# The order of score masks and swish gates on VectorE in a gated recurrence

**Trace summary.** The page is one execution under the profiler, slowest core; times in us unless marked ns, Lnnn a source line. Parts: engine busy times, 40 slices in busy tenths (PEclk is TensorE's granted clock), DMA queues, the critical chain, the costliest instruction groups (busy, mean ns, idle before and its releaser), DMA issues.

```text
span 1138.7 us, 11862 instructions
## 1 busy us (share of the span) xinstructions
PE 1041.7 (91%) x4714; PEld 543.9 (48%) x4714; DVE 462.4 (41%) x780; ACT 186.6 (16%) x487; POOL 97.6 (9%) x153
## 2 busy tenths in 40 slices
PE   6999999999999999999999999988876789987895
PEld 3577744555445446777657433332322233332331
DVE  4259734663764024004226763333222233322236
ACT  0147133434123101113101010000000000000001
POOL 1200001112005000000000010010000000000001
PEclk9999999999999999999999899999999899989997
DMA  8611140232232543202075899999999999999996
GB/s 259 240 55 38 56 153 0 69 122 84 75 111 90 197 148 148 74 31 118 1 292 209 327 384 429 427 427 427 425 426 427 428 425 427 426 426 428 421 411 228
DMA packets 56984, 281.51 MB, mean 247 GB/s; under 512 B 13333, under 2 KB 15253, under 8 KB 44130
## 3 DMA queue, kind: packets, MB, share of 16 engines
q1 hardware_dynamic: 44882, 262.57, 57.4%
q10 hardware_dynamic: 7152, 8.96, 2.2%
q0 software_dynamic: 4896, 9.23, 2.2%
HBM read 272.82 MB, written 22.81 MB: 260 GB/s over the span
## 4 chain that ended last, share of the span: by engine, by line
PE 73%; DMA 13%; DVE 5%; SPq 5%; issue 3%; another core or an unknown queue 1%; ACT 0%; DVEq 0%; POOL 0%; ACTq 0%; POOLq 0%
PE banks L520 24%; PE banks L508 14%; PE banks L923 12%; DMA arena<-in_exp_w_down_dram 10%; PE banks L913 7%; SPq L1167 4%; PE banks L524 3%; DMA arena<-expert_rows 2%; PE banks L775 2%; PE score_pair L749 2%; DVE arena L1758 1%; PE banks L880 1%; PE score_pair L574 1%; PE banks L608 1%; DMA arena<-in_w_in_dram 1%
## 5 line engine op out<-in xcount | busy, mean ns | idle before, releaser
L520 PE MATMUL banks<-arena 128*128 128x512 f32 x640 | 286.4, 601 | 2.5 <-DMA arena<-in_w_in_dram 1.8
L923 PE MATMUL banks<-arena 128*64 128x512 f32 x1024 | 236.1, 618 | 38.0 <-issue 36.1
L520 PEld LDWEIGHTS banks<-arena 128*128 128x128 f32 x640 | 119.9, 192 | 146.0 <-issue 144.1
L923 PEld LDWEIGHTS banks<-arena 128*64 128x64 f32 x1024 | 82.6, 142 | 187.8 <-issue 186.6
L508 PE MATMUL banks<-arena 128*128 128x288 f32 x640 | 156.1, 406 | 0.0
L913 PE MATMUL banks<-arena 128*64 128x512 f32 x512 | 117.7, 614 | 22.2 <-DMA arena<-in_exp_w_down_dram 12.8
L508 PEld LDWEIGHTS banks<-arena 128*128 128x128 f32 x640 | 121.4, 190 | 33.8 <-issue 0.4
L1373 ACT ACTIVATE arena<-banks 128x512 f32<-128x512 f32 (+6 forms) x135 | 61.6, 492 | 379.0 <-PE banks L520 115.1
L913 PEld LDWEIGHTS banks<-arena 128*64 128x64 f32 x512 | 37.8, 141 | 91.1 <-issue 76.4
L1596 ACT ACTIVATE arena<-banks,arena 128x512 f32<-128x512 f32 x17 | 11.7, 687 | 412.4 <-PE banks L923 385.7
L2147 DVE SCALAR_TENSOR_TENSOR arena<-banks,arena 128x512 f32<-128x512 f32 x34 | 25.4, 750 | 101.9 <-PE banks L913 95.0
(11 more groups left out here) (322 smaller groups left out, 952.3 us busy)
## 6 DMA issues: line engine op xcount, KB each, us to landing
arena<-in_exp_w_gate_dram SPq DMA_DIRECT2D x30, 2048.0 KB, 31.2
arena<-in_exp_w_up_dram SPq DMA_DIRECT2D x29, 2048.0 KB, 32.3
arena<-in_exp_w_down_dram SPq DMA_DIRECT2D x28, 2048.0 KB, 34.4
arena<-in_w_in_dram SPq DMA_DIRECT2D x7, 2048.0 KB, 8.6
arena<-in_exp_w_down_dram SPq DMA_DIRECT2D x16, 512.0 KB, 11.0
expert_rows<-arena SPq DMA_DIRECT2D x4, 1152.0 KB, 8.1
out_dram<-arena SPq DMA_DIRECT2D x4, 1024.0 KB, 10.5
arena<-in_w_mem_k_dram SPq DMA_DIRECT2D x2, 2048.0 KB, 9.6
```

The source lines that it names most:

```text
L520: ins = mm(b[:, :], x, w[:, k, :], start=k == 0, stop=k == KC - 1)
L923: ins = mm(bank[own, :], xgT[:, k, own], w[j][:, k, :], start=k == 0, stop=k == KC - 1)
```

**Old kernel.**

- time, median of 3 runs (lowest to highest): 1138.65 us (1138.18 to 1140.05)
- the profiled execution: time, span: 1140.41 us, 1138.7 us
- TensorE busy, share of the span: 1041.7 us, 91%
- VectorE busy, share of the span: 462.4 us, 41%
- mean DMA rate over the span: 247 GB/s
- chain of work that ended last, by engine: PE 73%, DMA 13%, DVE 5%, SPq 5%, issue 3%

**Computes.**

```python
scores = jnp.einsum("bhtd,bhsd,bhtsd->bhts", qc, kc, decay)   # causal inside a block
o = (jnp.einsum("bhts,bhsv->bhtv", scores, vc)
     + jnp.einsum("bhtd,bhdv->bhtv", qc * jnp.exp(b), s))
s_new = (jnp.exp(b_last[:, :, 0, :])[..., None] * s
         + jnp.einsum("bhsd,bhsv->bhdv", kc * jnp.exp(b_last - b), vc))
...
o_hg = rms_norm(o_hg, lw["hg_gnorm"]) * jax.nn.silu(hg.astype(jnp.float32)).reshape(B, T, HG_HEADS, HG_V_DIM)
```

**Modification.** The function of one head on VectorE is split in three: the mask of the prompt tiles' scores, the mask of the sample's scores, and the state updates. The prompt mask of head h+1 is issued behind the first of the two gates that follow head h (for head 3: right behind head 2's updates, ahead of the one gate there). The sample's mask stays just ahead of the state updates. No operation is added or taken away.

```diff
-            def hgrn_main(h):
+            def mask_scores(h):
                 ve.wait_ge(pt_full, 2 * h + 1)
                 v.copy_predicated(PT[:, 0:4, :], bdmask.unsqueeze(1).broadcast_to([P, 4, P]),
                                   pt_bank.rearrange("p (t c) -> p t c", t=4)).then_inc(pt_read, 1)
+
+            def mask_sample_scores(h):
                 ve.wait_ge(pt_full, 2 * h + 2)
                 v.copy_predicated(PT[0:DEC, SAMPLE, 0:DEC], bdmask[0:DEC, 0:DEC], pt_bank[0:DEC, 0:DEC]).then_inc(pt_read, 1)
+
+            def update_states(h):
...
+            mask_scores(0)
             for h in range(H):
-                hgrn_main(h)
-                for t in ((0, 1), (2, 3), (SAMPLE,), ())[h]:
-                    swish_gate(t)
+                mask_sample_scores(h)
+                update_states(h)
+                if h < 2:
+                    swish_gate(2 * h)
+                if h + 1 < H:
+                    mask_scores(h + 1)
+                if h < 3:
+                    swish_gate((1, 3, SAMPLE)[h])
```

**Predicted.** TensorE was taken to set the recurrence's pace except at two mask waits, with the experts' weight stream later keeping DMA fully busy. 4.3 us of waits plus 0.8 us of clock gave 5.1 us less: 1133.6 us, range 1131.8 to 1136.4.

**Outcome.** New time over old: 0.9944, so faster.

With the change the kernel takes 1132.85 us (median of 6 runs, 1132.30 to 1136.02); the kernel before, run beside it, 1139.53 us (1138.18 to 1140.96). The ratio is 0.9944, 95% interval 0.9933 to 0.9954: 6.4 us less, between 5.2 and 7.6.

The account below looks back on a forecast made before the run.

Parts of the forecast that it names:

- Both waits go: In the recurrence, TensorE's two 2.2 us waits for the prompt mask, ahead of the sample's scores, vanish: 4.3 us.
- The mask between the gates comes early enough: On VectorE the prompt mask follows the first swish gate, ending near 301.9 us instead of 307.0 us, before TensorE needs the bank.
- the forecast's 2.9 us: Claimed lead of the mask's end, near 301.9 us, over TensorE wanting the bank at 304.9 us.
- The states lose about 1 us against TensorE: First state starts about 1.1 us earlier, TensorE 2.2 us earlier; a 7 us projection on TensorE should hide the loss.
- the same 1.1 us: The sample's mask on VectorE, like the first state, was to start about 1.1 us earlier, from 307.42 us.
- The clock behind the second gap: Granted clock 0.84 for 11 us behind the second wait; worth up to 1.8 us, counted at about half, 0.8 us.
- The reason given for the half: Only 0.8 of 1.8 us clock gain was counted because the stretch before the second wait's clock reduction holds the gap.
- Nearly all of the gain reaches the end: Experts' weight stream, 425 GB/s with DMA fully busy, moves forward with earlier stages, passing on nearly all of 5.1 us.
- Head 3 has no wait and stays as it is: At head 3 of the recurrence TensorE had no mask wait, so nothing changes there.
- The rival: Clock reduction elsewhere or weight stream colliding with the experts' work, the gain swallowed: about 1141 us; slower given 0.03.

**Why the prediction was right, and where a term was too small.**

The main cause: TensorE no longer stands idle, twice 2.2 us, for VectorE's prompt mask, and its clock no longer falls behind such a gap. Within the recurrence that is 4.46 us of gaps and 1.6 us of clock, 6.03 us in the two traces; the measured gain is 6.4 us (5.2 to 7.6).

- Both waits go, 4.3 us. Right. The waits of the kernel after have no such entry. With the early mask at head 1 alone the kernel took 3.4 us less than before, at head 2 alone 3.5 us less, and each trace has one wait of 2.2 us left; so the gain follows the waits, and within the intervals it adds up.
- The mask between the gates comes early enough. Right: it ended at 301.6 us, and TensorE wanted the bank at 304.6 us, 3.0 us later (the forecast's 2.9 us are 3.0 by its own figures). The wait itself has to stay, as the sample's scores are written over those of the first prompt tile in that bank, which the mask must have copied. The Trainium skill, "PSUM — Partial Sum Buffer", section "PSUM bank collisions raise a hardware error", gives a further reason for the wait: TensorE may not write a bank and quadrant that VectorE is reading at that time. No run here shows that; each kernel here keeps the wait.
- The states lose about 1 us against TensorE, and it does not show. The point that it does not show held: in the kernel after TensorE had no wait up to the end of head 3. The size was too large: at head 1 the first state started 1.77 us earlier (not 1.1) and TensorE's sample scores 2.47 us, so the states lost 0.7 us. The sample's mask, for which the forecast gave the same 1.1 us, gains only 0.4 us by the forecast's own working (from 307.42 us to a gate's end near 307.0 us); it came 0.77 us earlier.
- The clock behind the second gap, 0.8 us, half of an upper bound of 1.8 us (0.16 of the clock missing over 11 us). Right in kind, too small in size: it is the mis-sized term. The traces of before and after differ by 1.6 us in the matmuls behind that gap, nearly the whole bound. With the gap filled with 2.3 us of unused matmuls, and the wait left in place, the kernel took 2.6 us less than before (1.3 to 3.9), the clock at 1.00 throughout. So the gap was the cause of the fall. The reason given for the half, that the stretch ahead of the fall holds the gap, does not size the term: in that stretch the clock was at 1.00, and all that was missing of it was missing behind the gap. The Trainium skill, "TensorE: Matmul & The Clock Gate", section "Part 1: The HAM clock gate", has the clock throttled by default and released by activity. The traces agree as to the direction: 0.84 to 0.86 in 11 us behind three of the six gaps of 2.2 us, and 1.00 throughout the recurrence in the kernels without such a gap.
- Nearly all of the gain reaches the end. Right. The output projection behind the recurrence starts 6.26 us earlier (373.25 and 366.99 us, 0.24 us of it from ahead of the recurrence), the first weight load of the experts is issued 6.27 us earlier, and the time is 6.4 us less; the stream then runs at 425 GB/s as before.
- Head 3 has no wait and stays as it is. Right: with its mask put back behind the gate the kernel took 1132.78 us, against 1132.85 us with the whole change.
- The rival, a clock fall elsewhere or a collision in the weight stream that ends the gain, did not come about in the median or in the trace: from 690 to 1100 us the clock was at 0.95 in both kernels. (Its price, 1.8 us on top of 1138.65 us, gives about 1140.5 us, not 1141.) One of the six executions with the change took 1136.02 us, at a mean clock of 0.971 where the others had 0.976 to 0.983; it left no trace, so what it met is open.

The total was forecast at 5.1 us less, from 1138.65 us; 6.4 us less were measured. Most of the difference, 0.8 us, is the clock's term; the rest is within the uncertainty of the measurement. The time itself, 1133.6 us forecast and 1132.85 us measured, came out closer than the gain by luck: run beside the change, the kernel before took 1139.53 us, 0.9 us more than the time that the forecast started from.

**What to carry to other kernels.**

When a busy engine waits for a short operation of a mostly idle one, look at what stands in front of that operation in the other's queue: here a mask of 0.7 us stood behind 10 us of gates that nobody was waiting for, and moving it past half of them was enough. Price a gap of TensorE at its idle time plus what the clock loses behind it, where it does; the matmuls just behind the gap, compared with the same matmuls elsewhere, show the second part. The new order on an engine that is busy for 41% of the span was worth the waits that it took away and the clock that fell behind them; the early mask that nobody waited for was worth nothing that could be seen.

**What the runs showed of the hardware.**

A gap of 2.16 us on TensorE, between stretches of full work with the clock at 1.00 (its upper level, 2.4 GHz), was enough for a fall of the granted clock to a mean of 0.84 to 0.86 over the next 11 us. It did not do so each time. In two executions of the kernel before, the first gap was followed by no fall and the second one by a fall. With only the first gap left the clock fell behind it, and with only the second left it did not fall in the profiled execution. That is three falls behind six gaps; at the ten places of the eight traces where such a gap was taken away or filled there was none. What decides is open.

The three falls were alike: the clock went down to 0.50, its lower level, and what was missing to 1.00, added up over slices of 1 us, came to 1.71 us each time. They did not begin at the same distance from the gap. In the first trace of the kernel before the slice in which TensorE resumed (330 to 331 us) was already at 0.65; with only the first gap left TensorE resumed at 306.00 us, the slice from 306 to 307 us was still at 1.00, and 0.50 was reached in the slice from 308 us. The cost was about 1.6 us when the fall came; in the trace with only the first gap left the projection behind it alone lost 1.7 us (8.83 against 7.13 us).

An f32 matmul of 512 columns is recorded as two matmuls: five of them, x10 in the row, held TensorE for 4.46 us, and five of 256 columns, also x10, for 2.32 us.
